# Feature blocks cut in three instead of two, and a new placement of the side programs, in the first chunk of a hybrid encoder

## The edit

Everything that changes concerns unit 0 (and the retention blocks of unit 1 that run with it). A dense block there is cut after its third and its sixth matmul (pieces of 3, 3 and 2) instead of after its fourth (4 and 4). The convolution blocks now come ahead of the attention blocks. Input tile 3 starts at step 21 instead of 14, retention at 28 instead of 18, attention at 57 instead of 30. In each engine's stream three `yield`s of the RWKV and attention programs are left out in unit 0: one before the second scores of each RWKV group, one before the transposes of its output, and one between the attention scores and the transposes of the probabilities. The last rotations of the attention inputs move behind the last block. RWKV still starts at step 12. The matching edits of ScalarE and VectorE are shown in part.

```diff
@@ -70,8 +70,6 @@
 
 def input_part(u):
 
-    if u == 0:
-        return MIX_PART + RET_PART + SWA_PART + CONV_PART
     return MIX_PART + ([] if u == 1 else RET_PART) + CONV_PART + SWA_PART
 
 
@@ -111,7 +109,7 @@
         _last[SMALL_BANK[_name]] = _name
 
 
-RWKV_START, INPUT_START, SIDE_START, ATTENTION_START = 12, 14, 18, 30
+RWKV_START, INPUT_START, SIDE_START, ATTENTION_START = 12, 21, 28, 57
 
 
 def all_blocks():
...
@@ -599,6 +598,7 @@
                 a.wait_ge(S["r_mix"], u)
                 for name in RET_PART:
                     yield
+                    yield
                     evac(u, name, row(name, n), ACT.Silu if name[1] == "g" else ACT.Copy)
                     yield
 
...
@@ -701,7 +703,8 @@
                     ins.then_inc(S["a_exp"], 1)
                     act(es[:n_], sk4[:n_], ACT.Exp).then_inc(S["a_es"], 1)
                     yield
-                    yield
+                    if u:
+                        yield
                     a.wait_ge(S["a_pt"], nth + 1)
                     for m in range(2 if j else 1):
                         rows_m = min(w - P * m, P)
@@ -869,7 +872,7 @@
                     if name == "sv":
                         pe.wait_ge(S["evA"], FREED[AT[u, "sq1"]])
                         rest(feature(u, "tq0", [(c("permS"), row("sq0", n))]))
-                    yield from dense(u, name, h, (3,) if u == 0 and i >= RWKV_START else ())
+                    yield from dense(u, name, h, (2, 5) if u == 0 and i >= RWKV_START else ())
                     if i == 3:
                         pe.wait_ge(S["lo_act"], 2 * u + 2)
                         for ct in range(2):
@@ -893,11 +896,10 @@
                             small(u, f"bo{ct}", [(c("ones"), temp(f"la{ct}", n))])
                     if name == "rv0":
                         rotations(u)
-                    if name == "sv":
-                        pe.wait_ge(S["evA"], FREED[AT[u, "sk"]])
-                        rest(feature(u, "tq1", [(c("permS"), row("sq1", n))]))
-                        rest(feature(u, "tk", [(c("permS"), temp("sk", n))]))
-                    yield
+                    yield
+                pe.wait_ge(S["evA"], FREED[AT[u, "sk"]])
+                rest(feature(u, "tq1", [(c("permS"), row("sq1", n))]))
+                rest(feature(u, "tk", [(c("permS"), temp("sk", n))]))
                 yield
 
             def rotations(u):
@@ -908,7 +910,7 @@
             def project_retention(u):
                 pe.wait_ge(S["in_hT"], tiles_of(u)[-1][0] + 1)
                 for name in RET_PART:
-                    yield from dense(u, name, h_of(u), (3,))
+                    yield from dense(u, name, h_of(u), (2, 5))
                     yield
 
             def tile_out(u, i, j, n):
@@ -1505,17 +1511,17 @@
                         v.tensor_copy(vbuf[:, 0, META:KPAD], vbuf[:, 1, WIN - HD:]).then_inc(S["a_kept"], 1)
                     if name == "sv":
                         rotate_swa(0, row("sq0", n), "tq0")
-                        rotate_swa(1, row("sq1", n), "tq1")
-                        rotate_swa(2, temp("sk", n), "tk")
-                        read_out(u, "sv")
-                        v.wait_ge(S["a_rope"], 3 * u + 3)
-                        k = step(v.tensor_copy(kbuf[:, :, KPAD:], temp("sk", n)[:, first:].rearrange("p (b s) -> p b s", b=2)))
-                        if c0:
-                            k = step(v.tensor_copy(kbuf[:, :, 0:META], temp("sk", n)[:, None, 0:META].broadcast_to([P, 2, META])))
-                        after(k)
-                        v.tensor_copy(kbuf[:, 1, META:KPAD], kbuf[:, 0, WIN - HD:])
-                        v.tensor_copy(vbuf[:, 1, META:KPAD], vbuf[:, 0, WIN - HD:]).then_inc(S["a_window"], 1)
-                    yield
+                    yield
+                rotate_swa(1, row("sq1", n), "tq1")
+                rotate_swa(2, temp("sk", n), "tk")
+                read_out(u, "sv")
+                v.wait_ge(S["a_rope"], 3 * u + 3)
+                k = step(v.tensor_copy(kbuf[:, :, KPAD:], temp("sk", n)[:, first:].rearrange("p (b s) -> p b s", b=2)))
+                if c0:
+                    k = step(v.tensor_copy(kbuf[:, :, 0:META], temp("sk", n)[:, None, 0:META].broadcast_to([P, 2, META])))
+                after(k)
+                v.tensor_copy(kbuf[:, 1, META:KPAD], kbuf[:, 0, WIN - HD:])
+                v.tensor_copy(vbuf[:, 1, META:KPAD], vbuf[:, 0, WIN - HD:]).then_inc(S["a_window"], 1)
                 yield
 
             def product_out(u, name):
...
```

## The program it belongs to

```python
for i in range(DEPTH):                       # DEPTH = 2
    proj = h @ w_in[i]
    p_conv, p_swa, p_ret, p_rwkv = split_cols(proj, IN_SIZES)
    y_conv = short_conv_mixer(p_conv, conv_w[i])         # b * causal_dwconv(c * xin, conv_w)
    y_swa  = swa_mixer(p_swa, swa_sinks[i], cos_a, sin_a)   # chunks of 64, window 128, sinks
    y_ret  = retention_mixer(p_ret, cos_r, sin_r)
    y_rwkv, v_first = rwkv7_mixer(p_rwkv, v_first, ...)
    mix = jnp.concatenate([y_conv, y_swa, y_ret, y_rwkv], axis=-1) @ w_out[i]
    h = layer_norm(ALPHA * h + mix, ln1_g[i], ln1_b[i])
    h = layer_norm(ALPHA * h + conv_glu_ffn(h, ...), ln2_g[i], ln2_b[i])
return h[:, N_META:]
```

## Baseline

| | before |
|---|---|
| time, median of 3 runs | 3325.04 us (3324.94 to 3325.45) |
| time of the profiled execution | 3324.94 us |
| span of its profile | 3322.8 us |
| mean granted TensorE clock | 0.994 |
| TensorE matmul busy | 3256.2 us, 98% |
| VectorE busy | 1351.4 us, 41% |
| ScalarE busy | 877.2 us, 26% |
| chain that ended last, share of TensorE | 96% |
| TensorE waiting from 75 to 200 us, which holds the interleaved part of unit 0 | 8.1 us: 5.1 for L1628, 1.9 for L1306, 0.9 for L498 and 0.2 for L594 |

### One profiled run, no edit

One profiled execution on the slowest core, in us unless ns is written; L12 is line 12 of the kernel. 1 busy time (PEld: TensorE's weight loads), 2 busy tenths in 40 slices (PEclk: granted clock), 3 DMA queues, 4 the chain that ended last, 5 costly groups with the idle time before them and its releaser, 6 DMA issues.

```text
span 3322.8 us, 51461 instructions
## 1 busy us (share of the span) xinstructions
PE 3256.2 (98%) x21652; PEld 2741.0 (82%) x21652; DVE 1351.4 (41%) x3195; ACT 877.2 (26%) x2580; POOL 34.2 (1%) x47
## 2 busy tenths in 40 slices
PE   8999999999999999999999999999999999998997
PEld 6788888888888888878888888888888888887886
DVE  4335551444515354153541545315453244523432
ACT  3313430224303232042420423104231133302211
POOL 0000000000000000000000000000000000000000
PEclk9999999999999999999999999999999999998998
DMA  6233334433444334433344433444334443443442
GB/s 203 71 118 122 96 127 140 146 132 97 140 152 140 123 106 151 156 126 121 104 132 152 133 109 109 140 152 133 109 128 152 154 135 100 135 153 119 159 152 95
DMA packets 128724, 433.76 MB, mean 131 GB/s; under 512 B 13280, under 2 KB 25696, under 8 KB 128368
## 3 DMA queue, kind: packets, MB, share of 16 engines
q1 hardware_dynamic: 127344, 426.28, 39.6%
q0 software_dynamic: 1152, 4.19, 0.3%
HBM read 426.22 MB, written 4.19 MB: 130 GB/s over the span
## 4 chain that ended last, share of the span: by engine, by line
PE 96%; DVE 2%; ACT 1%; issue 0%; DMA 0%; SPq 0%; POOL 0%; DVEq 0%; ACTq 0%; POOLq 0%
PE psum L802 66%; PE psum L1244 19%; PE psum L796 2%; PE psum L816 2%; PE psum L1050 1%; PE psum L1063 1%; PE psum L1007 1%; PE psum L1083 1%; PE psum L1066 1%; PE psum L1192 1%; PE psum L1175 0%; PE psum L1145 0%; ACT hT L518 0%; PE psum L1148 0%; DMA con<-in_consts 0%
## 5 line engine op out<-in xcount | busy, mean ns | idle before, releaser
L802 PE MATMUL psum<-hT,slots 128*128 128x256 f32 (+1 forms) x8832 | 2006.5, 385 | 15.2 <-ACT hT L518 7.3
L802 PEld LDWEIGHTS psum<-hT,slots 128*128 128x128 f32 x8832 | 1661.9, 190 | 296.3 <-issue 34.6
L1244 PE MATMUL psum<-gT,slots 128*128 128x256 f32 (+1 forms) x2816 | 618.5, 382 | 0.0
L1244 PEld LDWEIGHTS psum<-gT,slots 128*128 128x128 f32 x2816 | 535.0, 190 | 82.1
L1323 DVE SCALAR_TENSOR_TENSOR hT<-hT,psum 128x256 f32<-128x256 f32 (+1 forms) x128 | 54.4, 425 | 655.5 <-PE psum L1244 548.7
L739 ACT ACTIVATE last<-psum 128x2 f32<-128x2 f32 x352 | 60.2, 171 | 901.0 <-PE psum L802 900.9
L509 ACT ACTIVATE scr<-hT 128x256 f32<-128x256 f32 (+1 forms) x128 | 50.6, 420 | 707.0 <-DVE hT L1341 681.6
L802 PE MATMUL psum<-mixT,slots 128*128 128x256 f32 (+1 forms) x1024 | 229.1, 383 | 2.4 <-DVE hT L1323 1.8
L802 PEld LDWEIGHTS psum<-mixT,slots 128*128 128x128 f32 x1024 | 193.4, 190 | 36.8 <-issue 7.7
L1777 DVE TENSOR_SCALAR tmpG<-raw,par 128x256 f32<-128x256 f32 (+1 forms) x176 | 62.6, 356 | 385.9 <-ACT raw L740 385.8
L1777 DVE TENSOR_SCALAR gT<-raw,par 128x256 f32<-128x256 f32 (+1 forms) x176 | 62.4, 355 | 336.8 <-ACT raw L740 336.6
(11 more groups left out here) (238 smaller groups left out, 2396.5 us busy)
## 6 DMA issues: line engine op xcount, KB each, us to landing
slots<-in_weights SPq DMA_DIRECT2D x792, 512.0 KB, 3.4
hT<-in_x SPq DMA_DIRECT2D x8, 512.0 KB, 5.4
out<-prpt POOLq DMA_DIRECT2D x8, 512.0 KB, 3.0
tab<-in_tables SPq DMA_DIRECT2D x6, 512.0 KB, 4.9
con<-in_consts SPq DMA_DIRECT2D x1, 1562.0 KB, 10.7
tab<-in_tables SPq DMA_DIRECT2D x2, 544.0 KB, 5.5
par<-in_params SPq DMA_DIRECT2D x2, 386.5 KB, 5.5
con<-in_consts SPq DMA_DIRECT2D x1, 66.5 KB, 2.0
```

The source lines that it names most:

```text
L802: ins = mm(psum[:, i % 2, :n], lhsT, rhs, start=k == 0, stop=k == len(pairs) - 1)
L1244: ins = mm(psum[:, i % 2, :n], w[:, e * P:(e + 1) * P], gT[:, k, :n], start=k == 0, stop=k == KF - 1)
```

## Measured

The kernel now needs 0.55% more time.

The changed kernel takes 3343.96 us (3343.28 to 3344.55) against 3325.08 us: 1.0055 of the time before, 95% interval 1.0041 to 1.0069, so 18.9 us slower. The forecast was 3334 us with a range of 3325 to 3342.

A forecast was written before the change was run, and what follows sets the result against it. TensorE was taken to bound the kernel; 18.6 us of new waits against 9.4 us removed gave plus 9 us, so 3334 us, range 3325 to 3342 us, with a chance of 0.65 for slower.

The forecast's parts named there:

- 18.6 us of new costs: New TensorE waits forecast: attention with lower clock 9.6 us, end of RWKV 3, reciprocal 3, other short waits 3.
- 9.4 us removed: The most the change could win back: TensorE's old waits, 8.1 us, and 1.3 us of lower clock; 0.3% of the time.
- 1 us of new lower clock: Allowance of 1 us for TensorE's lower clock, counted within the 9.6 us of the attention.
- 1.3 us given back: Before the change, a piece behind one of the longest waits took 3.26 us instead of 1.99; those 1.3 us would go.
- the cover of the attention: Attention's scores-to-probabilities chain of 6.3 us behind two pieces of 2.5 us: 3.8 us waiting for each of two full tiles.
- the wait for the reciprocal: Around step 38 the 3.54 us reciprocal, with its products and a convolution, meets RWKV's state updates: 3 us.
- the other waits: Waits at RWKV's end, 3 us, and short ones in the tighter levels and input tiles, 3 us.
- RWKV's last transposes: End of RWKV: four shorter pieces, 5 us, instead of five, 8.9 us, while VectorE rotates attention inputs: 3 us of waiting.
- The input tiles and RWKV's levels: Other short TensorE waits in the tighter levels and input tiles: 3 us.
- the price of the waits in clock: Lower TensorE clock from the new waits: 1 us, against 1.3 us of old lower clock removed.
- the matmul work itself is unchanged: TensorE's matmul work stays the same, so the sum held no cost for it.

## Looking back

### Why the prediction was wrong

The direction was right, and so was the main mechanism, that finer pieces cover the chains of the other engines less; the size was half of the measured one. The prediction added up 18.6 us of new costs against 9.4 us removed, plus 9 us; the change costs 18.9 us, 3343.96 against 3325.08 us. What failed is TensorE's busy time. The sum had it 0.3 us shorter (1 us of new lower clock against 1.3 us given back, the matmul work unchanged), and it grew by 7.1 us, about 4.4 us of it by the clock. Its idle time grew by 10.7 us, where the forecast for the waits was 9.5 us.

**The main cause.** Cutting the dense blocks in three lets the side programs advance one step for every 2.7 matmuls (about 1.25 us) instead of four (about 2 us), with the number of steps in each chain kept or cut. Results that VectorE and ScalarE need as long for as before are asked for earlier, TensorE waits, and during or behind three of the waits its clock falls (behind one before the change); dense work remains at the end of the stage, where it covers nothing. With the cut alone put into the kernel before, the programs starting at the same blocks, the time is 3344.55 us, as much as the whole loss, although partly through other waits; 24.4 us of uninterrupted dense work then stand at the end of the stage, where the kernel before has 5.4 us and the changed kernel 7.2. With the cut alone undone in the changed kernel it falls by 11.7 us to 3332.31 us. The remaining 7.2 us are what the order of the blocks, the missing steps and the starts cost without the cut; with it they add nothing measurable, so the cut's share is 11.7 to 19.5 us, depending on what stands beside it. The two largest single costs are the attention's softmax chain, 9.7 us (with TensorE no longer waiting for it, 3334.22 us), and the retention's reciprocal ahead of RWKV's state update, 5.0 us (with it shortened to 32 of 544 columns, 3338.93 us); with both out, 3328.33 us.

**Right: the cover of the attention.** The prediction said that a chain of 6.3 us would stand behind 2.5 us of dense pieces and make TensorE wait 3.8 us for each of the two full tiles. It waited 4.0 and 3.6 us, and 0.9 us for the small tile. With four pieces instead of two between the scores and the transposes of the probabilities, and nothing left out, the full tiles waited 1.4 us each and the kernel took 3336.18 us, so cover is indeed what is missing.

**Nearly right: the wait for the reciprocal.** The retention's reciprocal on VectorE was said to meet RWKV's state updates, with its products and a convolution, and to cost 3 us; the two waits there were 2.9 and 1.0 us, the latter behind the convolution. The operation takes 3.54 us for 544 columns where the multiply of the same shape takes 0.73. The Trainium skill says in "VectorE: DVE Perf Modes", section "First, the fixed hardware budget", that this operation divides iteratively with a repeat count of 8; the trace agrees in that it is the longer one, but by a factor of 4.8, and no run shows that the repeats are the reason.

**Right in sum, wrong in place: the other waits.** RWKV's last transposes were to wait 3 us, because VectorE would rotate attention inputs meanwhile; they did not wait. VectorE ended the normalization that they need at 176.06 us, the dense pieces in front of them ended at the same time, and the rotations on VectorE began only at 179.4 us. Instead the rotations themselves cost 1.6 us, since a rotation's matmul waits for a PSUM bank that VectorE frees only behind RWKV's last products. The input tiles and RWKV's levels cost about 4 us instead of 3. All waits together were 18.6 us, against 17.6 forecast and 8.1 before.

**Wrong: the price of the waits in clock.** The sum took 1 us of lower clock for all new waits, and gave back 1.3 us of the old. Measured is 6.7 us of missing clock (the share of the clock not granted, times its duration) after against 1.7 before, 5.0 us more, of which about 4.4 us fell on work and 0.6 us into the waits themselves. The row that could have set the size was at hand: in the kernel before, one wait of 2.7 us was followed by 1.7 us of missing clock, and several waits of that length were forecast. The changed kernel had three dips, one of them twice as long as the others. Taking the attention chain away saved 6.2 us of waiting but 9.7 us of time, and the dip of double length was gone with it.

**Wrong: "the matmul work itself is unchanged".** The instructions are the same, but every change from dense pieces to the small matmuls of a side program (a seam) costs about 0.2 us. In the kernel before, four dense matmuls of 272 columns take 1.83 us within an uninterrupted run (64 instructions, two to a matmul, in 14.67 us) and 2.03 us from their start to that of the small matmuls behind them:

```profile
50.30 14.83 PE L802 MATMUL psum<-hT,slots 128*128 128x272 f32 x64
64.97 1.08 PE L816 MATMUL psum<-gT,con 128*128 128x272 f32 x4
...
160.66 2.10 PE L802 MATMUL psum<-hT,slots 128*128 128x272 f32 x8
162.69 1.15 PE L1050 MATMUL psum<-wset 64*64 64x64 f32 x32
```

From 75 us to the end of the stage TensorE's timeline has 43 separate dense runs after against 33 before, which makes 2 us; this is an estimate from the rows and no run isolated it. Clock and seams together, 4.4 and 2.0 us, are most of the 7.1 us of additional busy time that the prediction left out; the other 0.7 us is not attributed.

**What stays open.** What the missing yields, the order of the blocks and the starts cost or gain one by one was not separated. The attention's missing step was tried only by adding two, and both kernels with the other cut also move the step numbers of the starts, so that the programs begin at the same blocks. The 0.7 us of busy time and the 1.1 us behind the stage have no explanation.

### What to carry to other kernels

When independent programs are interleaved by hand, count for every handover the microseconds of matmul work between asking and needing, not the number of steps: finer pieces with the same number of steps take cover away (two pieces were 2.5 us here where the chain took 6.3). Compare that with the length of the chain from the timeline, and spend the dense work that is left over at the end of a stage on the chains that lack it. A wait of TensorE costs more than its length when the clock falls behind it; in the two chains that were taken out here the time saved was 1.6 and 1.7 times the waiting saved (9.7 to 6.2 us and 5.0 to 2.9 us).

### What the runs showed of the hardware that was not expected

- The length of a wait does not say whether the clock falls. In the changed kernel it fell during or behind waits of 4.00, 2.92 and 1.62 us, and did not behind one of 3.57 us (216.0 to 219.6 us, granted clock 1.00 up to 222 us). With the reciprocal shortened the same wait, again of 3.57 us, was followed by the lower clock (0.50 from 214 to 216 us), and the same matmuls behind it took 1.72 us instead of 1.09. The first line is from the changed kernel, the second from the one with the short reciprocal:

```profile
219.61 1.09 PE L799 MATMUL psum<-con,prpt 128*128 128x128 f32 x8 [3.57 <-DVE prpt L1740]
...
213.64 1.72 PE L799 MATMUL psum<-con,prpt 128*128 128x128 f32 x8 [3.57 <-DVE prpt L1741]
```

  With four pieces in the attention chain the clock did not fall behind two waits of 1.4 us.
- The clock can fall without a wait just ahead of it. In the kernel before with only the cut in three TensorE was busy all 20 us from 90 to 110 us, and yet the clock stood at 0.50 from 104 to 106 us: three dense matmuls took 2.87 us where the same took 1.54 us six microseconds earlier. Just before, from 101.3 to 103.2 us, it had run small matmuls of the side programs:

```profile
97.14 1.54 PE L804 MATMUL psum<-hT,slots 128*128 128x272 f32 x6
...
103.22 2.87 PE L804 MATMUL psum<-hT,slots 128*128 128x272 f32 x6
```

- ScalarE's table load of 1.28 us falls inside or outside a chain depending on what the interleaving puts between two exponentials: with the blocks cut in two it lengthened the attention chain by about 0.9 us and ate the gain of the longer pieces.
